# Last expert pair and final LayerNorm: scatters between the weight quarters, a last scatter in eight banks, sums taken with the additions, squares on ScalarE, output in five pieces

## The diff under test

In the last pair, the previous pair's scatters are put between the quarters of the gate/up product (two after each), and VectorE makes their additions ahead of the activation, the last two after it. The last scatter uses eight banks, one for each chunk, and starts a chunk as soon as its part of `ye_lo` is there. Its additions also write the sum of each row. ScalarE reads the first chunk of each half of the tokens for a rough mean, subtracts it and sums the squares of each chunk; VectorE puts sums and squares together into mean and variance for each half by itself, with the first half's statistics ahead of the last addition. ScalarE's square-root function is called once on a dummy ahead of this. The scaling of each half interleaves the two operations of neighbouring chunks. The output goes in five pieces, the last two of 512 columns. Three semaphores of an earlier stage are merged into one.

```diff
@@ -60,6 +60,7 @@
 TOPK, GROUPS, TOPG = 8, 8, 4
 PAIRS = E // 2
 SH_BANK = (2, 6, 7, 0, 1)
+END_BANK = (6, 7, 3, 2, 4, 5, 0, 1)
 CAP = 64
 ROUTED_SCALE = 2.5
 MASK_SCORE = -1e4
@@ -170,6 +171,7 @@
     bns = at("bns", 204, [P, TT, 4, 6])
     bna = at("bna", 204.25, [P, TT, 2])
     bnr = at("bnr", 204.5, [P, TT, 4])
+    lsum = at("ln2_sums", 204.5625, [P, 6, TT, 4])
     wrt_raw = at("wrt_raw", 192, [P, KT, E])
     hhi = at("hhi", 112, [P, KT, S], f32r)
     hlo = at("hlo", 128, [P, KT, S], f32r)
@@ -313,7 +315,7 @@
     dt_ps, dt_e, dt_l, dt_a, dt_w = sem("dt_ps"), sem("dt_e"), sem("dt_l"), sem("dt_a"), sem("dt_w")
     upz = sem("up_zeroed")
     dt_chain = sem("dt_chain")
-    mg = {n: sem("merge_" + n) for n in "y0_hi y0_lo y1_hi y1_lo y2_hi y2_lo y3_hi y3_lo gate_ok mul_ok block_ok ch sum_ok tr_ps hi_ok".split()}
+    mg = {n: sem("merge_" + n) for n in "y0_hi y0_lo y1_hi y2_hi y3_hi ys_lo gate_ok mul_ok block_ok ch sum_ok tr_ps hi_ok".split()}
     og = {n: sem("out_" + n) for n in
          "x_in res_ok ln_in stats_ok sd_ok scaled_ok tr_ps ht_ok hi_ok lo_ok w_in".split()}
     rt = {n: sem("router_" + n) for n in "ps exp_ok sel_ok rk_ps ch rounds_ok".split()}
@@ -321,7 +323,7 @@
     sh = {n: sem("shared_" + n) for n in "th_ok a_ok hi_ok lo_ok acc_ok dps".split()}
     ex = {n: sem("expert_" + n) for n in
          "gu_free wslot_ok y_split pick_ok pickw_ok ga_ps xg_act xg_dve th_ok a_ok ch at_ps at_ok pt_ps pt_ok y_ps y_ok "
-         "sc_ps acc_ok weigh_ch rank_ok out_ok g2 d_free".split()}
+         "sc_ps acc_ok weigh_ch rank_ok out_ok g2 d_free sq_ok".split()}
     gu_full = [sem(f"expert_gu_full{c}") for c in range(4)]
     d_full = [sem(f"expert_d_full{c}") for c in range(2)]
     VC = 35
@@ -390,12 +392,11 @@
         sp.wait_ge(ex["gu_free"], n_rounds * (4 * PAIRS) + START)
         sp.dma_start(lng[1][:, :], lnp[2].partition_broadcast(P)).then_inc(ex["g2"], 16)
         sp.dma_start(lnb[1][:, :], lnp[3].partition_broadcast(P)).then_inc(ex["g2"], 16)
-        for t in range(TT):
-            for c in range(2):
-                sp.wait_ge(og["scaled_ok"], 4 * TT + t * 4 + c * 2 + 2)
-                sl = slice(c * 1024, (c + 1) * 1024)
-                sp.dma_start(out[t * P:(t + 1) * P, sl], acc[t][:, sl]).then_inc(ex["out_ok"], 16)
-        sp.wait_ge(ex["out_ok"], 32 * TT)
+        for t, c, width in ((0, 0, 2), (0, 2, 2), (1, 0, 2), (1, 2, 1), (1, 3, 1)):
+            sp.wait_ge(og["scaled_ok"], 4 * TT + t * 4 + (c + width))
+            sl = slice(c * 512, (c + width) * 512)
+            sp.dma_start(out[t * P:(t + 1) * P, sl], acc[t][:, sl]).then_inc(ex["out_ok"], 16)
+        sp.wait_ge(ex["out_ok"], 16 * 5)
 
 
     started = [s[n] for n in "cv_ok cx_ps dec_ps dp_ps gs_ok kk_ok o_ps oss_ps p_ok pt_ps sc_ps vh_ok x_ok x_ps y1_ok "
@@ -681,7 +682,7 @@
                     dense_wide(pe, b * UW + (N_M0 + u), N_M0 + u, gates, xhi, xlo, WK * j, j == 0, j == 3)
                 else:
 
-                    pe.wait_ge(mg[f"y{n}_lo"], (PARTS, 1, 1, 1)[n])
+                    pe.wait_ge(mg["ys_lo" if n else "y0_lo"], (PARTS, 1, 2, 3)[n])
                     dense_wide(pe, b * UW + (N_M0 + u), N_M0 + u, outs, yhi[n], ylo[n], WK * (j - 4), j == 4, j == 5)
 
         def merge_turn(b):
@@ -823,6 +824,7 @@
                 it = four * 4 + u
                 buf, half = xg[u // 2], u % 2
                 gathers, scatters = not (last and u >= 2), not (first and u == 0)
+                end = last and u == 3
 
                 if half == 0:
                     pe.wait_ge(ex["xg_act"], it * 2 + 4 + START)
@@ -836,8 +838,15 @@
                                                   buf[:, 4 * c + k, CAP * (2 * half + j):CAP * (2 * half + j + 1)],
                                                   wgu_t[c][:, j, k, :], start=c == 0 and k == 0, stop=c == 3 and k == 3)
                     mi.then_inc(ex["gu_free"], 1)
-
-                if scatters:
+                    if end and c < 3:
+                        if c == 0:
+                            pe.wait_ge(ex["y_split"], it * 4 + START)
+                            pe.wait_ge(ex["pt_ok"], it + START)
+                        scatter(it * 8, (2 * c, 2 * c + 1))
+
+                if end:
+                    scatter(it * 8, (6, 7))
+                elif scatters:
                     pe.wait_ge(ex["y_split"], it * 4 + START)
                     pe.wait_ge(ex["pt_ok"], it + START)
                 else:
@@ -848,7 +857,7 @@
                 for j in range(3):
                     if gathers:
                         gather_block(4 * half + j, j, (0, 1), it * 2 + (4 + j // 2))
-                    if scatters:
+                    if scatters and not end:
                         scatter(it * 8, (2 * j, 2 * j + 1))
                 pe.wait_ge(ex["a_ok"], it + 1 + START)
                 for f in range(2):
@@ -887,9 +896,16 @@
         with pe.Fori(1, last_four) as four:
             four_pairs(four, False, False)
         four_pairs(last_four, False, True)
-        pe.wait_ge(ex["y_split"], last_four * 16 + 16 + START)
         pe.wait_ge(ex["pt_ok"], last_four * 4 + 4 + START)
-        scatter(last_four * 32 + 32, range(8))
+        pe.wait_ge(ex["acc_ok"], last_four * 32 + 32 + START)
+        for j in range(8):
+            t, c = j // 4, j % 4
+            if t == 0:
+                pe.wait_ge(ex["y_split"], last_four * 16 + (13 + c) + START)
+            for x, y in enumerate((yehi, yelo)):
+                mi = nc.tensor.matmul(bank[END_BANK[j]][:, :], pickT[:, t, :], y[:, c * 512:(c + 1) * 512],
+                                      start=x == 0, stop=x == 1)
+            mi.then_inc(ex["sc_ps"], 1)
 
 
     @block.scalar
@@ -1166,7 +1182,20 @@
         with act.Fori(1, last_four) as four:
             four_pairs(four, False, False)
         four_pairs(last_four, False, True)
-        norm_part(1)
+
+        nc.scalar.activation(lsum[:, 4, 0, 0:1], wslot[:, :], ACT.Sqrt)
+        for t in range(TT):
+            act.wait_ge(ex["acc_ok"], last_four * 32 + (33 + 4 * t) + START)
+            act.wait_ge(ex["sc_ps"], last_four * 32 + (33 + 4 * t))
+            nc.scalar.activation(bank[END_BANK[4 * t]][:, :], acc[t][:, 0:512], ACT.Copy, scale=-1.0 / 512,
+                                 accum_out=lsum[:, 2, t, 0:1]).then_inc(ex["sq_ok"], 1)
+            act.wait_ge(ex["sq_ok"], 5 * t + 1)
+            for c in range(4):
+                act.wait_ge(ex["acc_ok"], last_four * 32 + (33 + 4 * t + c) + START)
+                nc.scalar.activation(bank[END_BANK[4 * t + c]][:, :], acc[t][:, c * 512:(c + 1) * 512], ACT.Square,
+                                     bias=lsum[:, 2, t, 0:1], accum_out=lsum[:, 1, t, c:c + 1]).then_inc(ex["sq_ok"], 1)
+            act.wait_ge(og["stats_ok"], 2 + t)
+            nc.scalar.activation(bnr[:, t, 1:2], bnr[:, t, 0:1], ACT.Sqrt).then_inc(og["sd_ok"], 1)
 
 
     @block.vector
@@ -1467,7 +1496,7 @@
                     n = (8, 10, 14).index(u) + 1
                     dve.wait_ge(mg[f"y{n}_hi"], 1)
                     V.tensor_tensor(ylo[n][:, :, :], yT[:, n, :, :], yhi[n][:, :, :].bitcast(f32), ALU.subtract)\
-                        .then_inc(mg[f"y{n}_lo"], 1)
+                        .then_inc(mg["ys_lo"], 1)
                 if u in (7, 13, 19, 25):
 
                     n = u // 6 - 1
@@ -1683,6 +1712,10 @@
                 it = four * 4 + u
                 buf, half = 1 - u // 2, u % 2
                 gathers, scatters = not (last and u >= 2), not (first and u == 0)
+                end = last and u == 3
+                if end:
+                    dve.wait_ge(ex["acc_ok"], it * 8 + START)
+                    add_out(it * 8, range(6))
                 dve.wait_ge(ex["th_ok"], it + 1)
                 dve.wait_ge(ex["at_ps"], it + START)
                 V.scalar_tensor_tensor(eact[:, :], eth[:, :], 1.0, bank[3][:, 0:FE], ALU.add, ALU.mult)\
@@ -1691,18 +1724,20 @@
                 V.scalar_tensor_tensor(eact[:, :], eact[:, :], 0.5, bank[3][:, FE:2 * FE], ALU.mult, ALU.mult)\
                     .then_inc(ex["a_ok"], 1)
 
-                if scatters:
+                if end:
+                    add_out(it * 8, (6, 7))
+                elif scatters:
                     dve.wait_ge(ex["acc_ok"], it * 8 + START)
                     add_out(it * 8, (0, 1))
                 else:
                     dve.sem_inc(ex["acc_ok"], 8)
                 if gathers:
                     gathered(buf, 4 * half + 1, 1, 1, it * 4 + 8)
-                if scatters:
+                if scatters and not end:
                     add_out(it * 8, (2, 3, 4, 5))
                 if gathers:
                     gathered(buf, 4 * half + 3, 3, 1, it * 4 + 8)
-                if scatters:
+                if scatters and not end:
                     add_out(it * 8, (6, 7))
 
                 dve.wait_ge(ex["wslot_ok"], it + 1)
@@ -1725,15 +1760,48 @@
             four_pairs(four, False, False)
         four_pairs(last_four, False, True)
```

(49 more changed lines are left out.)

## What the kernel has to compute

```python
def expert_block(args):
    e, tok, wr = args
    xb = h[tok]
    y = (jax.nn.silu(xb @ w_gate[e]) * (xb @ w_up[e])) @ w_down[e]
    return y * wr[:, None].astype(h.dtype)

ys = lax.map(expert_block, (block_e, row_tok.reshape(NB, EXPERT_BLOCK), row_w.reshape(NB, EXPERT_BLOCK)))
routed = jax.ops.segment_sum(ys.reshape(R, D), row_tok, num_segments=N)
shared = (jax.nn.silu(h @ ws_gate) * (h @ ws_up)) @ ws_down
ff = routed + shared
...
h = layer_norm(ALPHA * h + ff, ln2_g[l], ln2_b[l])
```

## Where the time went without the edit

| | us |
|---|---|
| time, median of 3 runs (2286.63 to 2287.2) | 2286.75 |
| the profiled execution, its own time | 2286.57 |
| its span | 2284.8 |
| PE busy | 2218.9 (97%) |
| DVE busy | 1165.6 (51%) |
| ACT busy | 683.9 (30%) |
| DMA, mean over the span | 278 GB/s |
| output, four transfers of 512 KB, median from issue to landing | 2.6 |

### Its profile

How to read it: one execution, slowest core, us unless ns; L and a number is a source line. 1 busy time by engine, 2 the same in 40 slices (tenths; PEclk the granted TensorE clock), 3 DMA queues, 4 the chain that set the end, 5 groups by cost and what they waited for, 6 DMA issues and landing times.

```text
span 2284.8 us, 32458 instructions
## 1 busy us (share of the span) xinstructions
PE 2218.9 (97%) x12738; PEld 1603.6 (70%) x12738; DVE 1165.6 (51%) x1449; ACT 683.9 (30%) x739; POOL 12.9 (1%) x28
## 2 busy tenths in 40 slices
PE   8999999999999999999999899999999999999995
PEld 8999999999988888888887754444444444444441
DVE  6456666666765545455456733333434444444435
ACT  4333433334344333333444411111111111111110
POOL 1000000000000000000000000000000000000000
PEclk9999999999999999999999899999999999999998
DMA  7444444444445555555666389999999999999994
GB/s 280 148 159 147 160 145 154 152 149 139 148 166 195 192 189 197 186 199 185 233 219 257 133 374 428 427 428 428 428 428 429 428 429 429 428 428 429 428 428 199
DMA packets 62039, 635.45 MB, mean 278 GB/s; under 512 B 7408, under 2 KB 7536, under 8 KB 10240
## 3 DMA queue, kind: packets, MB, share of 16 engines
q1 hardware_dynamic: 60048, 627.30, 69.6%
q0 software_dynamic: 752, 4.75, 0.6%
q10 hardware_dynamic: 1152, 2.10, 0.2%
HBM read 632.02 MB, written 2.10 MB: 278 GB/s over the span
## 4 chain that ended last, share of the span: by engine, by line
PE 71%; DMA 19%; DVE 6%; ACT 2%; issue 2%; SPq 0%; ACTq 0%; DVEq 0%
PE bank L302 25%; PE bank L270 18%; DMA wgu<-wgu 17%; PE bank L835 12%; PE bank L876 5%; PE bank L524 3%; PE bank L784 3%; PE bank L794 3%; DVE wlo L1178 1%; ACT whi L917 1%; DMA raw<-units 1%; DVE wlo L1514 1%; DVE cv L1293 1%; DMA wdt_raw<-wdt 1%; PE bank L817 0%
## 5 line engine op out<-in xcount | busy, mean ns | idle before, releaser
L1178 DVE TENSOR_TENSOR wlo<-raw,whi 128x2048 fp32r<-128x2048 f32 x185 | 423.9, 2291 | 397.4 <-ACT whi L917 395.3
L917 ACT ACTIVATE whi<-raw 128x2048 fp32r<-128x2048 f32 x185 | 353.9, 1913 | 427.6 <-PE bank L302 320.1
L835 PE MATMUL bank<-wgu,xg 128*64 128x512 f32 x2048 | 448.9, 593 | 5.5 <-DMA wgu<-wgu 5.5
L835 PEld LDWEIGHTS bank<-wgu,xg 128*64 128x64 f32 x2048 | 145.4, 137 | 303.2 <-issue 281.5
L270 PE MATMUL bank<-xhi,whi 128*128 128x256 f32 x896 | 260.7, 291 | 3.9 <-DVE wlo L1178 3.9
L270 PE MATMUL bank<-xhi,wlo 128*128 128x256 f32 x896 | 253.4, 283 | 0.0
L270 PE MATMUL bank<-xlo,whi 128*128 128x256 f32 x896 | 253.4, 283 | 0.0
L876 PE MATMUL bank<-wd,eactT 128*64 128x512 f32 x1024 | 226.8, 595 | 0.0
L1688 DVE SCALAR_TENSOR_TENSOR eact<-eth,bank 128x256 f32<-128x256 f32 x32 | 13.5, 421 | 371.0 <-issue 206.5
L302 PE MATMUL bank<-whi,xhi 128*128 128x512 f32 x512 | 199.8, 390 | 0.0
L302 PE MATMUL bank<-whi,xlo 128*128 128x512 f32 x512 | 199.3, 389 | 0.0
(11 more groups left out here) (342 smaller groups left out, 3387.0 us busy)
## 6 DMA issues: line engine op xcount, KB each, us to landing
wgu<-wgu SPq DMA_DIRECT2D x128, 2048.0 KB, 21.6
raw<-units SPq DMA_DIRECT2D x204, 1024.0 KB, 4.9
wd<-wd SPq DMA_DIRECT2D x64, 2048.0 KB, 18.7
raw<-units SPq DMA_DIRECT2D x6, 512.0 KB, 6.9
stage<-units SPq DMA_DIRECT2D x2, 1024.0 KB, 12.9
h<-xtok POOLq DMA_DIRECT2D x2, 1024.0 KB, 9.1
out<-acc SPq DMA_DIRECT2D x4, 512.0 KB, 2.6
stage<-units SPq DMA_DIRECT2D x2, 512.0 KB, 9.2
```

The source lines that it names most:

```text
L835: mi = nc.tensor.matmul(bank[3][CAP * j:CAP * j + CAP, :], buf[:, 4 * c + k, CAP * (2 * half + j):CAP * (2 * half + j + 1)], wgu_t[c][:, j ...
L917: nc.scalar.activation(whi[u % SPLIT][:, :], raw[u % RAW][:, :], ACT.Copy).then_inc(hi_done, 1)
L1178: V.tensor_tensor(wlo[u % SPLIT][:, :], raw[u % RAW][:, :], whi[u % SPLIT][:, :].bitcast(f32), ALU.subtract).then_inc(lo_done, 1)
```

## Timing with the edit

Run time stayed within half a per cent, down by 0.39%.

The changed kernel takes 2277.61 us (median of 5 runs, 2275.57 to 2279.78); the kernel before took 2286.75 in the runs beside it (5 runs, 2285.86 to 2287.2). The ratio is 0.9961, with a 95% interval of 0.995 to 0.9971.

A forecast was written before the change was run, and what follows sets the result against it. The prediction saw the tail bound by a chain through TensorE, then VectorE. Gains of 1.2 (scatters), 4.8 (additions, statistics) and 0.2 us (output) made 6.2, with 0.6 taken for accumulator reads: 2281.2 us, range 2279.7 to 2283.2.

The forecast's parts named there:

- its largest term: After the last low half: additions and statistics on VectorE go from 13.9 us to about 9.1, a gain of 4.8 us.
- Additions and statistics: VectorE after the last low half: 13.9 us become about 9.1, with two chains of seven tiny operations coming back.
- The 0.6 us for reading accumulators: VectorE's summing additions may each pay an accumulator read, 0 to 1.5 us in all, of which 0.6 was taken.
- the two round trips to ScalarE for the root: Statistics behind the last low half: handling each half by itself brings back a second round trip for the root.
- Scaling ("stays": Scaling on VectorE at the kernel's end: its 12 us stay as they are.
- The scatters between the quarters: Last pair's gate/up: about 3.1 us of wait goes, last quarter ends about 2.2 later; some 1.2 us remain.
- three times 1.5: Last pair's gate/up quarters: 1.5 us estimated for each of three scatter pairs, with the change of operand shape.
- The forecast's 2.2: Last pair's gate/up product: its last quarter ends about 2.2 us later with scatters between the quarters.
- the idle time that it names: TensorE idles only 1.24 us ahead of the last gate/up quarter, which waits for its weights.
- the forecast's opening: Where the change acts, almost all weights have arrived; the tail is a chain through TensorE and then VectorE.
- Smaller pieces at the end: Output at the kernel's end: the smaller last output piece gives 0.2 us.
- The way to the other side: ScalarE table reloads at four changes, 1.283 us each, plus 0.19 us per summing addition: 6.2 becomes -0.4, time 2287.2 us.

## Afterwards

### Why the direction was right and the time too long

The forecast was faster, 2281.2 us in a range of 2279.7 to 2283.2; measured were 2277.61 us. The direction and the main mechanism were right, and four terms of the sum were sized wrongly; one of them, the new order of the scaling, was put at nothing.

**The main cause.** The kernel's end is a chain on VectorE, and the change took the statistics off it: row sums come out of the additions and squares run on ScalarE meanwhile. With the statistics alone put back on VectorE the kernel took 2282.06 us (2288.28 for the kernel before beside it), and the stretch from the end of the last low half (`ye_lo`) to the first scaling, together with that between the halves, rose from 7.99 to 12.02 us: 4.0 of the 8.9 us that the stages gained. The forecast had it in its largest term.

**The rest of the gain.** Putting the previous pair's scatters back behind the quarters lengthened the last pair's stretch up to the down product from 20.94 to 22.86 us, so that part is worth 2.0 us. Scaling chunk by chunk again took 11.69 us instead of 10.69: 1.0 us. Two banks instead of eight lengthened the way to the first scaling from 6.22 to 7.13 us: 0.9 us. Some 1.0 us more was not run by itself: before, the first addition started 0.96 us behind the end of the last low half, because all four chunks were waited for ahead of the first scatter; now it starts 0.09 us ahead of that end, and it did so with two banks too. The first product of the last scatter, which had waited 1.65 us for the low half and started at 2256.32, now starts at 2254.65. Together 4.0 + 2.0 + 1.0 + 0.9 + 1.0 = 8.9 us, against 8.7 us from the experts' first weights to the end of the span and 9.1 us in the medians.

**Additions and statistics (forecast 9.1 us plus 0.6 for accumulators, measured 7.99).** This step failed most, by 1.7 us: what stays on VectorE once the statistics are off it was sized too long. The 0.6 us for reading accumulators, set within ScalarE's 0.194 us for each, is nothing: VectorE's read takes 0.083 us under the start of the next addition, and summing additions start 0.61 us apart where plain ones start 0.60 apart. The 9.1 us are given as one sum, so the other 1.1 us can be divided only in part. Eight additions counted at the 0.683 us that the profile gives as the duration of one are 0.6 us too long, for additions that do not wait for each other start 0.61 us apart. The timeline before had it already: two additions together took 1.28 us, not 1.37. The Trainium skill's page "VectorE: DVE Perf Modes", section "The DRAIN you can't avoid", says that a next instruction that is not held starts before the one ahead of it has emptied the pipe; the additions agree, with 0.61 us from start to start at 0.683 us of duration. Where the last 0.5 us lies stays open; of the two round trips to ScalarE for the root, one costs the chain nothing, as the first half's root (0.20 us) runs beside the last addition.

**Scaling ("stays", measured 1.0 us less).** The forecast had no term for the new order of the scaling operations. A scaling operation that waits for the one straight ahead of it started 0.79 us after it, one that does not 0.66 us; with the next chunk's first operation put between, all start 0.66 us apart, and sixteen of them save 1.0 us. The same section of "VectorE: DVE Perf Modes" in the Trainium skill reports that eight copies took the same time with a semaphore after each as with one after the last. Here every operation posts a semaphore in either order, and the order in which the next operation waits for it took 11.69 us, the other 10.69.

**The scatters between the quarters (forecast 1.2 us, measured 2.0).** The mechanism was right: the last quarter came later, and the way from it to the down product became shorter. Two sizes were off. A quarter by itself issues in 8 x 0.43 = 3.44 us, so the three scatter pairs took 14.53 - 3 x 3.44 = 4.21 us, where the forecast had three times 1.5, and the last quarter came 1.84 us later, not 2.2. The forecast's 2.2 does not follow from the idle time that it names, for 4.5 - 1.24 is 3.3 us. Before, the three quarters ahead of the last took 12.69 us instead of 10.32, with waits for weights ahead of the third quarter as well as the fourth; 4.21 less these 2.37 us is the 1.84. So the forecast's opening, that almost all weights have arrived where the change acts, does not hold for this stage. From the last quarter's start to the transposes it became 3.1 us shorter, as forecast (8.16 to 5.04 us), and from there to the down product 0.7 us (2.05 to 1.37), where the forecast's sum leaves 0.3.

**Smaller pieces at the end (forecast 0.2 us, measured none).** From the end of the last scaling to the end of the span it was 3.02 us with 512 KB in the last piece and 3.07 with 256 KB. Both sizes show 2.6 us from issue to landing; why the smaller one lands no sooner was not tried.

**The way to the other side.** As a way to a slower kernel the forecast priced a table load at each change between squares and root, and 0.19 us for each summing addition. ScalarE loaded one table, 1.28 us beside the last scatters, as the kernel before did at the same place (2255.42 and 2255.48 us), and squares and root then ran without another. The summing additions paid nothing.

**Eight banks.** The forecast put all of VectorE's 1.7 us of idle time at the additions down to the banks. The 1.7 us are gone, but the banks own only 0.7 of them: before, VectorE waited 0.97 us ahead of the first addition and 0.23 us ahead of every second one after it, and with two banks put back only the waits ahead of every second one came back, 0.22 us each (the way as a whole grew by 0.9 us). The 0.97 us went with the last scatter's start chunk by chunk. The Trainium skill's page "Perfetto Trace Analysis", section "Matmul Optimizations", advises to use all eight banks; the runs agree, as with two the additions started 0.76 us apart on average instead of 0.61.

### What to carry to other kernels

In a tail where one engine carries the chain, count an operation by the time from its start to the next start, and take that from rows in which it waits for nothing: its duration in the profile holds an overlap (0.61 us from start to start at 0.68 of duration here), and where operations wait for the one straight ahead the distance is longer (0.79 us at 0.75). Then look for what the chain's passes can give as a by-product (a sum) and what an idle engine can take meanwhile (squares). Where two dependent operations run chunk by chunk, put another chunk's operation between them.

### What the runs showed that was not expected

The same kernel's time varies by 4 to 5 us from run to run (2275.57 to 2279.78 for the changed one, 2284.51 to 2289.88 in 16 runs of the kernel before), as much as some parts of the change are worth. The six traces show as large a difference far ahead of the last pair: the first pair's weights are issued between 1288.2 and 1292.2 us, and five of these kernels are the same up to there. Most of it is there by 170 us, where one and the same ScalarE operation starts between 169.28 and 172.55 us. One thing that differs on the way is TensorE's granted clock. TensorE is busy without a gap from 36 to 60 us, at the full 2.4 GHz first; then the clock falls to the level of 1.2 GHz (0.50) for a while. Over 48 to 64 us it is 0.79 on average in the two traces with first weights at 1288.2 and 1288.6, 0.68 in the three at 1289.9 to 1290.3 (the kernel before is one of them), and 0.57 in the changed kernel at 1292.2: the shorter the time at 1.2 GHz, the earlier the first weights. What makes the clock fall there was not tried. A single time thus tells nothing of a part worth 1 us, and a stage's length in the trace does.

VectorE's read of an accumulator (83 ns) cost nothing in a row of summing additions: summing additions started 0.61 us apart, plain ones 0.60. ScalarE's is longer (187 ns), and a square with its read takes 0.70 us from start to start, a little slower than VectorE's additions; the last square of the first half still ended in time for the small operation that needed it.
